# Carrying a running total of gates in row 0 of the next tile, in a gated-linear-attention layer on eight cores

### What does this kernel compute?

```python
proj = h @ w_in
q, k, v, r, a_low = jnp.split(proj, [qk, 2 * qk, 2 * qk + vd, 2 * qk + 2 * vd], axis=-1)
log_a = jax.nn.log_sigmoid((a_low @ w_a2 + b_a).astype(f32)) / GLA_TAU
...
lc = jnp.cumsum(chunks(log_a, GLA_DK), axis=2)
lend = lc[:, :, -1:]
...
g_chunk = jnp.exp(lend[:, :, 0])
d_state = jnp.einsum('bcshd,bcshv->bchdv', k * jnp.exp(lend - lc), v)

def step(s, inp):
    g, ds = inp
    return g[..., None] * s + ds, s
...
o = o + jnp.einsum('bclhd,bchdv->bclhv', q_fwd, s_prev)
...
h = h + y.astype(h.dtype)
h = h + swiglu_ffn(rmsnorm(h, norm_ffn_g[i]), ffn_w_gu[i], ffn_w_down[i])
return rmsnorm(h, final_norm_g)
```

### What was edited?

From the third pair (p of 2 and more) `decays_passed` is gone, and from the second pair it is gone for tile 1. In its place VectorE adds row 0 of the tile's gates to row 0 of the PSUM bank (`total`, 1x512), which gives the running total up to and with this tile. ScalarE and VectorE split that row into high and low parts and write it over row 0 of the next tile's gates (`row_hi`, `row_lo`). The next tile's `decays` then starts the bank anew with the weights `carried`, a triangle whose row 0 is all ones, so the total reaches every row. `decays` of tile 0 moves behind all keys of tile 0, and that of tile 1 moves behind `low_rank` and the first half of the keys of tile 1. ScalarE's and VectorE's orders in the pair are changed with it: on VectorE `decayed_keys(p, 1)` now stands ahead of `variances` and `roots`, followed by `total(p, 1)`. The zero slots come first, and a mark (`real`, 0 or 1 for each slot) multiplies the gates when they are split. The low part's operation becomes a multiply-subtract. The masks for the scores and the ring's unit 3 are loaded later.

```diff
-        ident = const[:, 3, :]
+        ident = const[:, 4, :]
 
         ones, xT_squares = key_lo[0][:, 0, :], sb("xT_squares", GATES, [P, KD, OWN])
-        after, upto, border = (tri[:, n, :] for n in range(3))
+        after, upto, border, carried = (tri[:, n, :] for n in range(4))
+        total_row = sb("total_row", RINGS + 28 * KB, [1, QK])
...
+        CARRIED = 2
+
+        def rows_carried(p, i):
+
+            return 2 * (p - CARRIED) + i + 1
...
+            for u in range(3):
+                load_unit(u)
+            sp.wait_ge(a_done, PAIRS + 1)
             sp.dma_start(future[:, :, :], future_mask).then_inc(future_loaded, 16)
-            for u in range(4):
-                load_unit(u)
+            sp.wait_ge(row_lo_done, rows_carried(PAIRS - 1, 1))
+            load_unit(3)
...
-                add_gates(i, after, p == 0 and i == 0, r_done)
+                if p < CARRIED:
+                    add_gates(i, after, p == 0 and i == 0, r_done)
+                else:
+
+                    pe.wait_ge(row_lo_done, rows_carried(p, i))
+                    pe.wait_ge(decayed, 2 * p + i)
+                    add_gates(i, carried, True, r_done)
...
-                    keys(p, 0, 0, 4)
+                    keys(p, 0)
                     decays(p, 0)
-                    keys(p, 0, 4)
-                decays_passed(p, 0)
-                decays(p, 1)
+                if p == 1:
+                    decays_passed(p, 0)
+                    decays(p, 1)
                 if p > 1:
                     low_rank(p + 1)
-                    keys(p, 1)
-                    if p < PAIRS - 1:
-                        decays_passed(p, 1)
-                if p > 1:
+                    keys(p, 1, 0, 4)
+                    decays(p, 1)
+                    keys(p, 1, 4)
                     gates(p + 1)
                 for c in range(KD):
                     outer(p - 1, c)
                     if p == 1 and c == 0:
-                        decays_passed(p, 1)
                         gates(p + 1)
...
-                if p == PAIRS:
-                    act.wait_ge(r_done, 2 * PAIRS)
+                if p >= CARRIED:
+                    act.wait_ge(r_done, 2 * p)
                 elif p > 0:
                     act.wait_ge(r_summed, 2 * p)
-                hi(gate_hi[:, part, :], gate[:, part, :]).then_inc(gate_hi_done, 1)
+                act.activation(gate_hi[:, part, :], gate[:, part, :], ACT.Copy, scale=real[:, p:p + 1])\
+                    .then_inc(gate_hi_done, 1)
+
+            def row_hi(p, i):
+                act.wait_ge(gate_lo_done, gates_parts(p))
+                act.wait_ge(total_done, rows_carried(p, i))
+                hi(gate_hi[0:1, i, :], total_row[:, :]).then_inc(row_hi_done, 1)
...
                 decay(p, 0)
-                squares(p + 1, [0])
-                decay(p, 1)
-                rank_hi(p + 1)
+                if p < CARRIED:
+                    squares(p + 1, [0])
+                    decay(p, 1)
+                    rank_hi(p + 1)
+                else:
+                    row_hi(p, 1)
+                    squares(p + 1, [0])
+                    rank_hi(p + 1)
+                    rows_hi(p, 0)
+                    decay(p, 1)
                 squares(p + 1, [1])
                 guess_root(p + 1)
-                rows_hi(p, 0)
+                if p < CARRIED:
...
                 gates_hi(p + 1)
+                if p + 1 < PAIRS:
+                    row_hi(p + 1, 0)
...
+                if p >= CARRIED:
+                    dve.wait_ge(total_done, rows_carried(p, 0) if p < PAIRS else rows_carried(PAIRS - 1, 1))
...
-                lo(gate_lo[:, part, :], gate[:, part, :], gate_hi[:, part, :]).then_inc(gate_lo_done, 1)
+                dve.scalar_tensor_tensor(out=gate_lo[:, part, :], in0=gate[:, part, :], scalar=real[:, p:p + 1],
+                                         in1=gate_hi[:, part, :].bitcast(F32), op0=ALU.mult, op1=ALU.subtract)\
+                    .then_inc(gate_lo_done, 1)
+
+            def total(p, i):
+
+                to = (p, 1) if i == 0 else (p + 1, 0)
+                n = rows_carried(*to)
+                dve.wait_ge(decayed, 2 * p + i + 1)
+                if n > 1:
+                    dve.wait_ge(row_lo_done, n - 1)
+                dve.scalar_tensor_tensor(out=total_row[:, :], in0=gate[0:1, i, :], scalar=real[0:1, p:p + 1],
+                                         in1=ps[0:1, BANK_R, :], op0=ALU.mult, op1=ALU.add).then_inc(total_done, 1)
+
+            def row_lo(p, i):
+                dve.wait_ge(row_hi_done, rows_carried(p, i))
+                lo(gate_lo[0:1, i, :], total_row[:, :], gate_hi[0:1, i, :]).then_inc(row_lo_done, 1)
...
             for p in range(1, PAIRS):
+                if p >= CARRIED:
+                    total(p, 0)
                 decayed_keys(p, 0)
+                if p >= CARRIED:
+                    row_lo(p, 1)
                 rank_lo(p + 1)
-
-                if p == 1:
-                    decayed_keys(p, 1)
+                decayed_keys(p, 1)
+                if p < PAIRS - 1:
+                    total(p, 1)
                 variances(p + 1)
                 if p == 1:
                     add_outer(0, 0)
                 roots(p + 1)
-                if p > 1:
-                    decayed_keys(p, 1)
                 gates_in(p + 1, 0)
...
+                if p + 1 < PAIRS:
+                    row_lo(p + 1, 0)
...
-    made[:, 3] = u == s
-    made[0:CHUNK, 4, 0] = 1.0
-    made[CHUNK:, 4, 1] = 1.0
-    made[0:CHUNK, 4, 3] = 1.0
+    made[:, 3] = (u > s) | (u == 0)
+    made[:, 4] = u == s
...
         rows[PAIRS] = tokens[core * OWN:(core + 1) * OWN].reshape(NT, P, D)
-        for p in range(core):
-
-            first = (core - 1 - p) * OWN
-            rows[p] = tokens[first:first + OWN].reshape(NT, P, D)[::-1]
+        real = np.zeros((P, PAIRS + 1), tokens.dtype)
+        real[:, PAIRS - core:] = 1.0
+        for back in range(core):
+
+            first = (core - 1 - back) * OWN
+            rows[PAIRS - core + back] = tokens[first:first + OWN].reshape(NT, P, D)[::-1]
```

More of the change, by code:

```diff
@@ L124, in layer @@
         ring_lo = [sb(f"ring_lo{n}", RINGS + 4 * KB * n + 2 * KB, [P, COLS], F32R) for n in range(RING)]
[L127 to L133, removed]
+        b_gate, const_in = small("b_gate", [P, QK]), small("const_in", [P, 5 * P + 4])
+        const = const_in[:, 0:5 * P].rearrange("p (m n) -> p m n", m=5)
+        segments = const_in[:, 5 * P:]
+        tri = small("tri", [P, 4, P], F32R)
+        first_in = small("first_in", [P, 3 * KD + KD * RANK + PAIRS + 1])
+        real = first_in[:, 3 * KD + KD * RANK:]
         gain = first_in[:, 0:3 * KD].rearrange("p (m k) -> p m k", m=3)
-        wa_raw = first_in[:, 3 * KD:].rearrange("p (k r) -> p k r", k=KD)
+        wa_raw = first_in[:, 3 * KD:3 * KD + KD * RANK].rearrange("p (k r) -> p k r", k=KD)
         wa_scaled = small("wa_scaled", [P, KD, RANK])
         wa2_raw = sb("wa2_raw", X + 16 * KB, [6 * RANK, QK])
+        wa_at = at
         wa_for_hi, wa_for_lo = (small(n, [P, KD, 6 * RANK], F32R) for n in ("wa_for_hi", "wa_for_lo"))
+        future = sb("future", wa_at, [P, H, CHUNK], I32)
         wa2_parts = small("wa2_parts", [6 * RANK, QK], F32R)
@@ L183, in layer @@
         r_done, r_summed, decayed = sem("r_done"), sem("r_summed"), sem("decayed")
+        total_done, row_hi_done, row_lo_done = sem("total_done"), sem("row_hi_done"), sem("row_lo_done")
         k_done, key_done, key_hi_done, key_lo_done = (
@@ L1048, in _ @@
             pool.wait_ge(const_loaded, 16)
-            pool.tensor_copy(tri[:, :, :], const[:, 0:3, :]).then_inc(tri_ready, 1)
+            pool.tensor_copy(tri[:, :, :], const[:, 0:4, :]).then_inc(tri_ready, 1)
             def keys_lo(p, i):
@@ L1521, in constants @@
     u, s = np.arange(P)[:, None], np.arange(P)[None, :]
-    made = np.zeros((P, 5, P), np.float32)
+    made = np.zeros((P, 6, P), np.float32)
     made[:, 0] = u > s
@@ L1525, in constants @@
     made[:, 2] = 1.0 * ((u >= CHUNK) & (u <= s)) - 1.0 * ((u < CHUNK) & (u > s))
-    made[:, 3] = u == s
-    made[0:CHUNK, 4, 0] = 1.0
-    made[CHUNK:, 4, 1] = 1.0
-    made[0:CHUNK, 4, 3] = 1.0
+    made[:, 3] = (u > s) | (u == 0)
+    made[:, 4] = u == s
+    made[0:CHUNK, 5, 0] = 1.0
+    made[CHUNK:, 5, 1] = 1.0
+    made[0:CHUNK, 5, 3] = 1.0
     rows, cols = np.arange(P)[:, None] % CHUNK, np.arange(CHUNK)[None, :]
@@ L1548 @@
     made, future = constants()
+    w_low = rows_by_part(w_in[:, cuts[1]:]).reshape(P, -1)
     gains = np.stack([np.asarray(g)[0].reshape(KD, P).T for g in (norm_mix_g, norm_ffn_g, gla_norm_g)], axis=1)
@@ L1552 @@
         "w_vr": rows_by_part(w_in[:, cuts[0]:cuts[1]]),
-        "first_small": np.concatenate([gains.reshape(P, -1), rows_by_part(w_in[:, cuts[1]:]).reshape(P, -1)], axis=1),
         "w_a2": np.concatenate([np.asarray(gla_w_a2)[0]] * 6, axis=0),
@@ L1559 @@
         "gate_bias": np.repeat(np.asarray(gla_b_a).reshape(1, QK), P, axis=0),
```

(10 more changed lines are left out.)

### What did one profiled run look like?

One profiled execution on the slowest core, in us unless ns is written; L12 is line 12 of the kernel. 1 busy time (PEld: TensorE's weight loads), 2 busy tenths in 40 slices (PEclk: granted clock), 3 DMA queues, 4 the chain that ended last, 5 costly groups with the idle time before them and its releaser, 6 DMA issues.

```text
span 518.9 us, 6347 instructions; the slowest of 8 cores (515.4 to 518.9 us)
## 1 busy us (share of the span) xinstructions
PE 504.2 (97%) x2380; PEld 419.7 (81%) x2380; DVE 326.0 (63%) x543; ACT 278.0 (54%) x460; POOL 27.1 (5%) x27
## 2 busy tenths in 40 slices
PE   6899999999999999999999999999999999999994
PEld 4678788888888888888888888888888888888884
DVE  3769858485757577774355576767755666654644
ACT  3568845454545453433445664855645655554642
POOL 1301101010101010000000000000000000000001
PEclk8799999999999999999999999999999999999998
DMA  7932304040407002054354267566666666666652
GB/s 192 345 125 76 135 0 163 0 163 1 163 1 247 7 1 81 2 165 119 104 140 121 82 183 213 170 198 172 188 182 193 184 181 189 186 184 197 190 154 82
DMA packets 32926, 71.08 MB, mean 137 GB/s; under 512 B 3488, under 2 KB 3744, under 8 KB 32000
## 3 DMA queue, kind: packets, MB, share of 16 engines
q1 hardware_dynamic: 32752, 70.41, 45.2%
q10 hardware_dynamic: 144, 0.26, 0.1%
HBM read 69.61 MB, written 1.05 MB: 136 GB/s over the span
## 4 chain that ended last, share of the span: by engine, by line
PE 94%; DVE 2%; DMA 2%; ACT 1%; issue 0%; SPq 0%; DVEq 0%; ACTq 0%
PE ps L537 16%; PE ps L538 16%; PE ps L541 16%; PE ps L368 12%; PE ps L369 12%; PE ps L370 12%; DMA wk_raw<-w_qk 2%; PE ps L381 1%; PE ps L440 1%; PE ps L439 1%; PE ps L388 1%; PE ps L671 1%; PE ps L558 1%; PE ps L621 1%; PE ps L622 1%; PE ps L403 1%
## 5 line engine op out<-in xcount | busy, mean ns | idle before, releaser
L1197 DVE SCALAR_TENSOR_TENSOR ring_lo<-ring_raw,first_in,ring_hi 128x512 fp32r<-128x512 f32 x144 | 101.0, 748 | 25.1 <-ACT ring_hi L809 24.3
L809 ACT ACTIVATE ring_hi<-ring_raw,first_in 128x512 fp32r<-128x512 f32 x144 | 96.1, 718 | 32.9 <-DMA ring_raw<-w_vr 9.1
L537 PE MATMUL ps<-ring_hi,hT_hi 128*128 128x512 f32 x176 | 69.6, 396 | 0.0
L538 PE MATMUL ps<-ring_hi,hT_lo 128*128 128x512 f32 x176 | 68.6, 390 | 0.0
L541 PE MATMUL ps<-ring_lo,hT_hi 128*128 128x512 f32 x176 | 54.3, 390 | 0.0
L368 PE MATMUL ps<-wk_hi,xT_hi 128*128 128x512 f32 x128 | 51.6, 404 | 1.2 <-DVE key L1176 0.6
L369 PE MATMUL ps<-wk_lo,xT_hi 128*128 128x512 f32 x128 | 51.0, 398 | 0.0
L370 PE MATMUL ps<-wk_hi,xT_lo 128*128 128x512 f32 x128 | 50.9, 398 | 0.0
L368 PE MATMUL ps<-key_hi,x_hi 128*128 128x512 f32 x112 | 44.3, 395 | 0.1
L369 PE MATMUL ps<-key_lo,x_hi 128*128 128x512 f32 x112 | 43.7, 390 | 0.0
L370 PE MATMUL ps<-key_hi,x_lo 128*128 128x512 f32 x112 | 43.7, 390 | 0.0
(11 more groups left out here) (196 smaller groups left out, 916.4 us busy)
## 6 DMA issues: line engine op xcount, KB each, us to landing
ring_raw<-w_gu SPq DMA_DIRECT2D x88, 256.0 KB, 3.4
ring_raw<-w_down SPq DMA_DIRECT2D x44, 256.0 KB, 3.0
x_stage<-x SPq DMA_DIRECT2D x8, 1024.0 KB, 8.4
ring_raw<-w_vr SPq DMA_DIRECT2D x32, 256.0 KB, 2.7
xT_raw<-xT SPq DMA_DIRECT2D x7, 1024.0 KB, 5.9
ring_raw<-w_out SPq DMA_DIRECT2D x16, 256.0 KB, 2.8
wk_raw<-w_qk SPq DMA_DIRECT2D x4, 512.0 KB, 9.8
ring_raw<-w_qk SPq DMA_DIRECT2D x8, 256.0 KB, 5.6
```

The costliest lines, as they stand in the source:

```text
L537: pe.matmul(ps[:, banks[t], :], l_hi[:, k, tok(t)], w_hi, start=first, stop=False)
L538: pe.matmul(ps[:, banks[t], :], l_lo[:, k, tok(t)], w_hi, start=False, stop=False)
L809: act.activation(ring_hi[slot][:, :], ring_raw[slot][:, :], ACT.Copy, scale=by)\
L1197: dve.scalar_tensor_tensor(out=ring_lo[slot][:, :], in0=ring_raw[slot][:, :], scalar=by, in1=ring_hi[slot][:, :].bitcast(F32), op0=ALU.mul ...
```

### What were the times without the change?

| | before |
|---|---|
| median of 3 runs | 520.61 us (520.56 to 521.26) |
| the profiled execution, its time | 520.81 us |
| its span on the slowest core | 518.9 us |
| TensorE busy | 504.2 us, 97% of the span |
| VectorE busy | 326.0 us, 63% |
| ScalarE busy | 278.0 us, 54% |
| TensorE's share of the chain that ended last | 94% |
| spans of the eight cores | 515.4 to 518.9 us |
| granted TensorE clock, mean of a core | 0.987 to 0.994 |

### What was predicted before the run?

The prediction took TensorE to bound the kernel: 520.6 us less 4.6 for removed matmuls plus 9.8 for new waits is 525.8, put at 525.0 us, range 517.5 to 527.5.

### Faster or slower?

Slower: a run takes 1.2% more time than it did.

The changed kernel takes 527.0 us (median of 4 runs, 525.78 to 527.5) against 520.59 us before. The ratio is 1.0118 with a 95% interval of 1.0098 to 1.0138: slower, by about 6 us.

A forecast was written before the change was run, and what follows sets the result against it.

The forecast's parts named there:

- TensorE bounds the pairs, so a new wait costs its full length: TensorE, 97% busy and 94% of the chain: a removed matmul is worth its pace, a new wait costs its full length.
- VectorE's new order costs 2.1 us in each of pairs 2 to 5 and 1.4 in pair 6: Before step 2 of `outer`: total and variance to roots delay the add; TensorE waits 8.4 us in pairs 2 to 5, 1.4 in pair 6.
- The shading of the sum from 525.8 down to 525.0: Whole kernel: the sum of 525.8 us was put down as 525.0, as the wait may be somewhat shorter.
- Twenty removed matmuls give 4.6 us: TensorE, pairs 1 to 6: ten `decays_passed` of two matmuls go, at 0.228 us each, saving 4.6 us.
- The chain that makes the carried row (exponential, total, split) hides behind TensorE's work: Between `decays` of tiles 0 and 1: about 3 us of chain should hide behind over 4 us of TensorE matmuls.
- Start and tail stay as they are: Start and tail of the program: claimed to stay as they are.
- The rival: Pairs: roots' chain overlaps more or TensorE reaches step 2 later; waits under 0.4 us, 516.5 us; faster by over 0.2%: 0.20.

### Why was the prediction right, and where its sizes were off?

The forecast was slower, 525.0 us in a range of 517.5 to 527.5; 527.0 us was measured, near the upper end.

**The main cause.** The kernel is slower because VectorE, which works in program order, now does `total` and the whole way from variance to roots between the end of a pair's keys and the first `add_outer`, while TensorE's step 2 of the outer products waits for that add. The trace shows five new waits of 7.6 us in total, the same on all eight cores. With the variance and roots alone put back ahead of the keys the changed kernel took 521.2 us instead of 527.0. With nothing but the new order of keys and roots given to the kernel before, it rose from 520.7 to 528.6 us.

**TensorE bounds the pairs, so a new wait costs its full length: right.** Each of the three stretches between the gates of pair 3 and pair 6 grew by about 1.06 us: 1.92 us of wait and slow restart less four matmuls of 0.228 is 1.01.

**VectorE's new order costs 2.1 us in each of pairs 2 to 5 and 1.4 in pair 6: right, slightly too large.** Measured were 1.92 and 1.28 us, 9.0 us in all instead of 9.8. In pair 5 of the changed trace TensorE was ready for step 2 at 162.45; the add started at 163.53 and released it at 164.26. `total` took 0.73 us on VectorE, as was put down for it; with `total` of tile 1 cut to two columns of 512 the kernel took 524.1 us, so that part is real as well. The shading of the sum from 525.8 down to 525.0, because the waits might be shorter, was the wrong way for the time, though the waits were shorter.

**Twenty removed matmuls give 4.6 us: the mis-sized step.** Six of them, 1.4 us, are removed in the stretches between the gates of pair 1 and pair 3. On six of the eight cores these shrank by only about 0.3 us (41.9 to 41.6 us), and on the other two they did not shrink. The prediction dealt with waits in pairs 2 to 6 alone. In pair 1 the new `total` also stands ahead of the first two copies of the outer products. From the start of tile 1's keys to the second copy VectorE took 2.78 us before and 3.43 after, and step 3, which waits for that copy, now starts 0.71 us behind the matmul ahead of it, where it was 0.23. The next distance is 0.34, where it was 0.32, so 0.50 us is lost there. On core 4 a wait of 0.4 us for the rows' low part ahead of step 0 is new too. All this is read from the trace; no run isolated it. With 0.3 us instead of 1.4 for these six and the measured waits the sum is 520.6 - 3.5 + 9.0 = 526.1 us.

**The chain that makes the carried row (exponential, total, split) hides behind TensorE's work: right.** In pair 5 the low part of tile 1's row was ready at 154.4 us, and the matmuls that need it started at 156.01. The list of TensorE's waits names no row. The row costs only the room that it takes on VectorE.

**Start and tail stay as they are: right as far as it shows.** From the first weight unit to the last matmul a core takes 292.6 to 292.7 us in both traces. The pairs explain about 5.7 us (6.0 from pair 3 on, less 0.3) of the 6.4 between the medians; the median span of a core rose by 5.8. The rest stays open. In the profiled executions alone the slowest core's start varies by more than that.

**The rival: the waits stay under 0.4 us a pair, the 20 matmuls carry through and the time is 516.5 us.** It did not happen in the changed kernel, whose waits were 1.0 to 1.7 us. With VectorE's and ScalarE's work rearranged so that the waits at step 2 vanish, the changed kernel took 519.1 us. The direction was right, but the full worth of the matmuls was not to be had even then: four losses of 0.23 us at step 4 (0.9 us) and 1.1 us in pair 1 are nearly the whole difference between the 2.5 us gained in the pairs and 4.6.

### What carries over to other kernels?

When TensorE is the bound, look at the wait that other engines owe it next, and write down what stands ahead of that instruction in the other engine's program order. An engine that is busy 63% of the time can be full in the 3 us that count: here one line moved cost 8 us, more than all removed matmuls could give. An instruction that waits for another engine (a variance, a trip to ScalarE for the root's guess) belongs ahead of the event that opens the narrow stretch, so that its latency falls into time when the engine would idle. Then look at the next wait: with the first one gone here, a smaller one appeared two steps later.

### What did the runs show of the hardware that was not expected?

A row of one partition costs as much as a full tile, within 3%. On the changed kernel's tile `total_row` (count, then duration min/median/max in ns):

```profile
L1216 DVE SCALAR_TENSOR_TENSOR total_row<-gate,first_in,ps x10: 725/727/735, 52.9 to 179.4; 1x512 f32<-1x512 f32 x10
L728 ACT ACTIVATE gate_hi<-total_row x10: 630/632/635, 64.6 to 180.2; 1x512 fp32r<-1x512 f32 x10
L1105 DVE TENSOR_TENSOR gate_lo<-total_row,gate_hi x10: 670/676/680, 66.3 to 180.9; 1x512 fp32r<-1x512 f32 x10
```

The 128x512 forms of these operations took 743 ns (the keys' operation, in the mean), 630 ns (ScalarE's split, of the weight units) and 686 ns (VectorE's split, of `GT`). The Trainium skill, "VectorE: DVE Perf Modes", section "Why `tensor_reduce` can't reduce along partition axis", says that VectorE streams along the free dimension and that each of the 128 partition lanes is a pipeline of its own. These rows agree: with 512 columns each, one partition and 128 take the same time.

After a short wait for an add TensorE loses a little more than the wait: the first matmul's row is 0.50 us long and the distance to the second is 0.34 instead of 0.228, at a granted clock of 1.00. That is 0.11 us for each wait, and it is the same after a wait of 0.35 us as after one of 1.66. It is the same even where the list shows no wait, as at step 4 of the kernel that was rearranged so that the waits at step 2 vanish (0.35, then 0.34).

In five of the six profiled executions the slowest core is the one that was latest at the start. In the changed kernel core 4 reached the gates of pair 1 at 36.0 us and core 1 at 33.6, with a granted clock of 0.86 over the first 36 us and 0.90 over the first 34; their spans ended 2.1 us apart (523.8 and 521.7), and from pair 3 on all cores have the same stretches. In 15 of the 20 later executions of before (the one at 590.6 us not counted), and in all four of after, the span of the slowest core is more than 1.5 us above that of the median core. That this is always the late start is not shown; only the profiled executions have traces. It is in the measured time, so kernels that differ by 2 us are better told apart by their stretches or by the median core.
